# First feed-forward groups in plain blocks, down products one piece behind, weight splits in another order

## The chip, the cores and the metric

One core of a Trainium2 chip runs the whole program. The metric is the device time in microseconds (us) of one launch; the kernel before takes 2778.4 us, the median of three runs between 2775.4 and 2781.34. The core has five engines with a queue of their own each: PE (TensorE, matrix products; its weight loads are listed as PEld), DVE (VectorE), ACT (ScalarE), POOL (GpSimd) and SP (SyncE, which here issues most DMAs). An engine takes its instructions in the order in which they are written; between engines only semaphores order them.

## The reference

One step of a one-layer streaming encoder on 1072 tokens of width 1024: 16 meta tokens, 1024 prompt frames and 32 frames of a running stream. Cut to what matters here:

```python
def swiglu(x, wg, wu, wd):
    return (jax.nn.silu(x @ wg) * (x @ wu)) @ wd
def ffn_step(h, g, b, wg, wu, wd):
    return layer_norm(ALPHA * h + 0.5 * swiglu(h, wg, wu, wd), g, b)
```

The layer is: `ffn_step`, then a mixer (sparse attention beside a gated recurrence, HGRN2), whose two outputs go through projections, are gated by sigmoids, added and multiplied by `w_out`, then `layer_norm`, then a second `ffn_step`. The hidden width is 2816. All is float32.

## The kernel before

**Products.** A float32 product is made of three fp32r products: an operand is split into a head (`hi`, a rounded copy) and a rest (`lo`, what the copy left), and `hi*hi + hi*lo + lo*hi` is summed in a PSUM bank. So every weight tile and every token operand is split first: a copy on ACT, a subtraction on POOL (weights, lines 419 and 423) or DVE (token operands). Tokens lie along the free axis in 4 pieces of 268.

**Phases.** The front loads and transposes the tokens, runs the first feed-forward (FFN1) and starts its norm. Then come the input projections (`ixp`), an indexer, the mixers, and the back: the mixers' output, its norm, the second feed-forward (FFN2), the last norm. Each phase writes, for each engine, a list of its instructions by hand; the order of work is that order, and the semaphores.

**A feed-forward** goes through 11 groups of 256 hidden columns. For each of gate (u = 0) and up (u = 1) a group forms a 2x2 block product in 7 block products instead of 8 (sums of blocks take the place of the eighth): `product(i, u, o, s)` with o = 0 to 6 and s = 0, 1 (two halves of the tokens), 12 matmuls each, 336 in a group; then 32 `down` products of 6 matmuls, 192 in a group. Two halves share the PSUM banks of a u: product o = 3 adds to a bank that a later one reuses, so product o = 4 waits until ACT has copied out what o = 3 left there (`u2_copy`, line 561, one copy for each s), o = 5 until ACT's copy of o = 2 (`d2_copy`, line 557) is made, and so on:

```python
if o >= 2:
    pe.wait_ge({2: self.d0, 3: self.c11, 4: self.u2, 5: self.d2, 6: self.c22}[o], ...)
```

The weights of a group arrive in three DMAs of 1 MB: gate, up, down. The raw down weights (`raw_dn`) share the memory of the raw gate and up weights, so SP issues the down load (line 395) only when POOL has made the rest of the last up operand, number 13:

```python
sp.wait_ge(self.wlo_done, i * self.OPERANDS + 14)
self.load_down(sp, i)
```

18 operands of a group pass through 6 slots; ACT splits operands 14 to 17 out of the down weights. `act_up` (line 645) writes ACT's order for u = 1, `dve_up` (line 730) DVE's: sums of the parts, the gate times the up part (line 594), then the rest of the hidden operand (line 602), for which ACT makes the head (line 598). The first group of each feed-forward has an order of its own (`START`), since its token operands come out of the load or the norm before.

**Norms** run a piece at a time: mean by PE over DVE's sums, `centre` on DVE, squares on ACT, variance by PE, deviation on ACT, a reciprocal and `scale` on DVE, `shift` on ACT.

**The mixers' output** goes over four pairs of 128-column tiles. For a pair and a piece there are two `up` products (24 matmuls each for the two sources), DVE gates and adds them to a `mix` operand, and 8 `down` products of 6 matmuls are added to y. Weights of `w_a`, `w_b` (up) and `w_out` (down) come through one raw buffer each (lines 2507 and 2517), split by ACT (2543, 2552) and POOL (2626, 2631). SP reads the gates (line 2503) and y (2526) back from HBM at the start.

Of the kernel before, what the change touches and what calls it, by code (L numbers as in the profile page):

```python
# [23 lines left out]
P = 128  # L24
# [120 lines left out]
class Load:  # L145
# [3 lines left out]
    def __init__(self, c, dram, banks):  # L149
        self.c, self.dram = c, dram  # L150
        rows = [(c.HID_HI, 4), (c.H_LO + 13824, 5)]
# [4 lines left out]
        self.turned, self.y_done = c.sem("ld_turned"), c.sem("ld_y")  # L156
# [14 lines left out]
    def turn(self, pe, t):  # L171
# [4 lines left out]
        if t >= 2:  # L176
            pe.wait_ge(self.y_done, t - 1)
# [5 lines left out]
    def copies(self, act, t):  # L183
        t0, n = TT[t]
        act.wait_ge(self.turned, t + 1)
        for q in range(2):
            ins = act.activation(self.c.y[:, 4 * q:4 * q + 4, t0:t0 + n],
                                 self.psT[t % 2][q][:].rearrange("p (k t) -> p k t", k=4)[:, :, 0:n], ACT.Copy)
        ins.then_inc(self.y_done, 1)


class Norm:
# [74 lines left out]

    def heads(self, act, n):
        for q in range(2):
            self.shift(act, n, q)  # L270
            act.wait_ge(self.shifted, KD * n + 4 * q + 4)
            act.activation(self.cols(self.c.h_hi, n, 4 * q, 4 * q + 4), self.cols(self.c.y, n, 4 * q, 4 * q + 4),
                           ACT.Copy).then_inc(self.hi_done, 1)
# [13 lines left out]
    def centre(self, dve, n):  # L287
        dve.wait_ge(self.mean_mm, n + 1)
        for q in range(2):
            y = self.cols(self.c.y, n, 4 * q, 4 * q + 4)  # L290
            dve.tensor_tensor(y, y, self.bank(n).unsqueeze(1).broadcast_to([P, 4, PW]), ALU.subtract).then_inc(self.centred, 1)

    def scale(self, dve, n):
        dve.wait_ge(self.sd_done, n + 1)
        dve.reciprocal(self.rstd[:], self.sd[:]).then_inc(self.rstd_done, 1)
        dve.wait_ge(self.rstd_done, n + 1)
        dve.wait_ge(self.centred, 2 * n + 2)
        dve.wait_ge(self.sq_done, 4 * n + 4)
        for q in range(2):
            y = self.cols(self.c.y, n, 4 * q, 4 * q + 4)  # L300
            dve.tensor_tensor(y, y, self.rstd[:].unsqueeze(1).broadcast_to([P, 4, PW]), ALU.mult).then_inc(self.scaled, 1)


class Ffn:
# [10 lines left out]

    LAST = GROUPS - 1
    STEADY = [(o, s) for o in range(7) for s in range(2)]
    START = [(0, 0), (1, 0), (2, 0), (3, 0), (4, 0), (5, 0), (0, 1), (1, 1), (2, 1), (3, 1), (6, 0), (4, 1), (5, 1), (6, 1)]
    SLOTS, OPERANDS, RESULTS = 6, 18, 60
    BLOCKS = {"11": (0, 0), "22": (1, 1), "21": (1, 0), "12": (0, 1)}  # L320
# [4 lines left out]
    def __init__(self, c, st, dram, name):  # L325
# [10 lines left out]
        place = lambda o, half: c.X_OPS + size * ((8 + 2 * o if o < 3 else 2 * (o - 3)) + half)  # L336
# [6 lines left out]
        (self.raw_in, self.added, self.whi_done, self.wlo_done, self.mm, self.d0, self.c11, self.d2, self.u2, self.c22, self.c21, self.silu_done,  # L343
         self.prod_done, self.hhi_done, self.hid_done, self.y_done, self.xsum_done, self.xhi_done) = (
            sem(n) for n in ("raw_in", "added", "whi", "wlo", "mm", "d0", "c11", "d2", "u2", "c22", "c21", "silu", "prod", "hhi", "hid",
                             "y", "xsum", "xhi0"))
        self.xhi_done = [self.xhi_done, sem("xhi1")]
        self.xlo_done = [sem(f"xlo{o}") for o in range(7)]
# [3 lines left out]
    def after(self, u, o, s, start=False):  # L352

        order = self.START if start and u == 0 else self.STEADY
        return 14 * u + order.index((o, s)) + 1

    def at(self, i, u, o, s):

        return i * self.RESULTS + self.after(u, o, s, isinstance(i, int) and i == 0)

    def consumed(self, i, idx):

        if idx < 14:
            u, o = divmod(idx, 7)
            return i * self.RESULTS + max(self.after(u, o, s, isinstance(i, int) and i == 0) for s in range(2))
        return i * self.RESULTS + (28 + 8 * (idx - 13))

    def slot_free(self, eng, i, idx):

        if idx >= self.SLOTS:  # L370
            eng.wait_ge(self.mm, self.consumed(i, idx - self.SLOTS))
        elif not (isinstance(i, int) and i == 0):
            eng.wait_ge(self.mm, (i - 1) * self.RESULTS + (28 + 8 * (idx - 1) if idx >= 2 else 26 + 2 * idx))
# [11 lines left out]
    def operand(self, t, idx):  # L385
        return t[idx % self.SLOTS][:].rearrange("p (k m) -> p k m", m=256 if idx >= 14 else P)

# [9 lines left out]
    def loads(self, sp):  # L397

        def rest(i):
            sp.wait_ge(self.wlo_done, i * self.OPERANDS + 7)  # L400
            self.load_up(sp, i, 1)
            sp.wait_ge(self.wlo_done, i * self.OPERANDS + 14)
            self.load_down(sp, i)
        rest(0)
        with sp.Fori(1, GROUPS) as i:
            sp.wait_ge(self.wlo_done, i * self.OPERANDS)
            self.load_up(sp, i, 0)
            rest(i)
# [3 lines left out]
    def split(self, act, i, idx):  # L412

        u = min(idx // 7, 2)
        act.wait_ge(self.raw_in, (i * 3 + (u + 1)) * 16)
        if idx < 14 and idx % 7 in (2, 3, 4, 6):
            act.wait_ge(self.added, i * 8 + (4 * u + {2: 1, 4: 2, 3: 3, 6: 4}[idx % 7]))
        self.slot_free(act, i, idx)
        act.activation(self.operand(self.w_hi, idx), self.source(idx), ACT.Copy).then_inc(self.whi_done, 1)  # L419

    def rest(self, pool, i, idx):
        pool.wait_ge(self.whi_done, i * self.OPERANDS + (idx + 1))
        pool.tensor_tensor(self.operand(self.w_lo, idx), self.source(idx), self.operand(self.w_hi, idx).bitcast(F32),  # L423
                           ALU.subtract).then_inc(self.wlo_done, 1)

    def add(self, dve, i, u, k):

        a11, a12, a21, a22 = (self.raw[:, h:h + 4, j * P:(j + 1) * P] for h, j in ((0, 0), (4, 0), (0, 1), (4, 1)))
        base = i * 8 + 4 * u
        if k == 0:  # L430
            dve.wait_ge(self.raw_in, (i * 3 + (u + 1)) * 16)
            self.slot_free(dve, i, 7 * u + 2)
            ins = dve.tensor_tensor(self.source(7 * u + 2), a11, a21, ALU.subtract)
        else:
            dve.wait_ge(self.added, base + k)
            if k == 1:
# [2462 lines left out]
```

## Time and profile before

| what | value |
|---|---|
| median of three runs | 2778.4 us (2775.4 to 2781.34) |
| the profiled execution | 2786.36 us, its span 2784.7 us |
| instructions | 51434 |
| PE busy | 2568.4 us, 92% of the span |
| granted TensorE clock, mean over the span | 0.963 of full speed |

The profile is of one execution, whose time is 8 us above the median. Busy is the time in which an engine worked; idle time of PE counts where nothing else could have been late in its place. The granted clock is the share of 2.4 GHz that TensorE ran at: 1.00 is full, 0.50 is its lower level of 1.2 GHz.

### The profile page before, as it was taken

How to read it: one execution, taken by the hardware profiler on the slowest of the kernel's cores; microseconds unless marked ns; L12 is line 12 of the kernel's file. 1: busy time of each engine (PE TensorE's matmuls, PEld its weight loads, DVE VectorE, ACT ScalarE, POOL GpSimd, SP SyncE). 2: the span in 40 equal slices, each digit the busy share in tenths (PEclk: the TensorE clock that was granted, in tenths of full speed). 3: DMA queues.
4: the chain of work that ended last, by engine and by line, in shares of the span. 5: the costliest groups of instructions: out<-in, count | busy, mean ns of one | idle time of the engine just before them, and what ended most of it. 6: DMA issues, size and time to landing. Idle time of an engine off the chain costs nothing. (4 is left out here: it accounts for less than half of the span.)

```text
span 2784.7 us, 51434 instructions
## 1 busy us (share of the span) xinstructions
PE 2568.4 (92%) x18756; PEld 2497.5 (90%) x18756; DVE 1633.1 (59%) x3541; ACT 978.3 (35%) x1954; POOL 786.2 (28%) x538
## 2 busy tenths in 40 slices
PE   5999999999989999999989886988689999999996
PEld 5999999999978789999978776988689999999995
DVE  4545545555465689999456664565664444554547
ACT  5333333333254552222445563001433333333332
POOL 3433333333311012222112211111143333333333
PEclk7999999999999999999999888999799999999998
DMA  2111111111112012222120004221011111111112
GB/s 94 46 46 45 51 55 45 46 60 45 48 48 74 24 28 72 94 93 87 53 95 2 9 1 141 71 71 39 1 46 46 49 56 45 45 45 45 45 53 86
DMA packets 148286, 149.36 MB, mean 54 GB/s; under 512 B 20753, under 2 KB 135025, under 8 KB 148161
## 3 DMA queue, kind: packets, MB, share of 16 engines
q1 hardware_dynamic: 144704, 134.48, 15.4%
q10 hardware_dynamic: 3456, 13.17, 1.2%
q8 instruction: 83, 1.36, 0.2%
q14 instruction: 43, 0.34, 0.0%
HBM read 123.82 MB, written 23.79 MB: 53 GB/s over the span
## 5 line engine op out<-in xcount | busy, mean ns | idle before, releaser
L504 PE MATMUL ffn_ps<-ffn_xh,ffn_wh 128*128 128x268 f32 x2464 | 712.2, 289 | 42.8 <-DVE ffn_xl L481 20.3
L505 PE MATMUL ffn_ps<-ffn_xl,ffn_wh 128*128 128x268 f32 x2464 | 709.8, 288 | 0.0
L506 PE MATMUL ffn_ps<-ffn_xh,ffn_wl 128*128 128x268 f32 x2464 | 709.7, 288 | 0.0
L423 POOL TENSOR_TENSOR ffn_wl<-ffn_raw,ffn_wh 128x512 fp32r<-128x512 f32 x264 | 348.8, 1340 | 648.7 <-ACT ffn_wh L419 648.7
L504 PEld LDWEIGHTS ffn_ps<-ffn_xh,ffn_wh 128*128 128x128 f32 x2464 | 470.1, 191 | 46.5 <-issue 46.3
L505 PEld LDWEIGHTS ffn_ps<-ffn_xl,ffn_wh 128*128 128x128 f32 x2464 | 469.6, 191 | 0.1
L506 PEld LDWEIGHTS ffn_ps<-ffn_xh,ffn_wl 128*128 128x128 f32 x2464 | 469.4, 190 | 0.0
L72 PE MATMUL ffn_ps<-ffn_hid_hi,ffn_wh 128*128 128x268 f32 x1408 | 407.5, 289 | 28.0 <-DVE ffn_hid_lo L602 20.2
L73 PE MATMUL ffn_ps<-ffn_hid_lo,ffn_wh 128*128 128x268 f32 x1408 | 405.6, 288 | 0.0
L74 PE MATMUL ffn_ps<-ffn_hid_hi,ffn_wl 128*128 128x268 f32 x1408 | 403.7, 287 | 0.0
L72 PE MATMUL ixp_ps<-h_hi,ixp_hi 128*128 128x384 f32 (+1 forms) x1032 | 340.2, 330 | 10.4 <-POOL ixp_lo L1109 3.9
L616 DVE TENSOR_TENSOR y<-y,ffn_ps 128x268 f32<-128x268 f32 x640 | 265.4, 431 | 140.4 <-PE ffn_ps L74 140.0
L73 PE MATMUL ixp_ps<-h_lo,ixp_hi 128*128 128x384 f32 (+1 forms) x1032 | 337.6, 327 | 0.0
L74 PE MATMUL ixp_ps<-h_hi,ixp_lo 128*128 128x384 f32 (+1 forms) x1032 | 336.9, 326 | 0.0
L72 PEld LDWEIGHTS ffn_ps<-ffn_hid_hi,ffn_wh 128*128 128x128 f32 x1408 | 267.1, 190 | 33.4 <-issue 23.8
L74 PEld LDWEIGHTS ffn_ps<-ffn_hid_hi,ffn_wl 128*128 128x128 f32 x1408 | 267.8, 190 | 0.0
L73 PEld LDWEIGHTS ffn_ps<-ffn_hid_lo,ffn_wh 128*128 128x128 f32 x1408 | 266.5, 189 | 0.2
L1109 POOL TENSOR_TENSOR ixp_lo<-ixp_raw,ixp_hi 128x1024 fp32r<-128x1024 f32 x43 | 112.5, 2618 | 513.1 <-ACT ixp_hi L1104 513.1
L419 ACT ACTIVATE ffn_wh<-ffn_raw 128x512 fp32r<-128x512 f32 x264 | 154.1, 624 | 247.2 <-DVE ffn_raw L440 120.1
L72 PEld LDWEIGHTS ixp_ps<-h_hi,ixp_hi 128*128 128x128 f32 x1032 | 195.9, 190 | 11.5 <-issue 7.1
L73 PEld LDWEIGHTS ixp_ps<-h_lo,ixp_hi 128*128 128x128 f32 x1032 | 196.3, 190 | 0.1
L74 PEld LDWEIGHTS ixp_ps<-h_hi,ixp_lo 128*128 128x128 f32 x1032 | 195.9, 190 | 0.0
(318 smaller groups left out, 4304.2 us busy)
## 6 DMA issues: line engine op xcount, KB each, us to landing
ffn_raw<-in_ffn_wg SPq DMA_DIRECT2D x22, 1024.0 KB, 5.1
ffn_raw<-in_ffn_wu SPq DMA_DIRECT2D x22, 1024.0 KB, 5.2
ffn_raw_dn<-in_ffn_wd SPq DMA_DIRECT2D x22, 1024.0 KB, 4.8
ixp_raw<-in_w_in SPq DMA_DIRECT2D x39, 512.0 KB, 3.6
spill<-y ACTq DMA_DIRECT2D x24, 536.0 KB, 2.7
mo_sig<-spill SPq DMA_DIRECT2D x64, 134.0 KB, 3.1
y_spill<-y SPq DMA_DIRECT2D x4, 1072.0 KB, 5.3
y<-y_spill SPq DMA_DIRECT2D x4, 1072.0 KB, 9.1
```

The lines of the kernel that those rows point to most:

```text
L72: pe.matmul(out, w_hi, x_hi, start=first, stop=False)
L73: pe.matmul(out, w_hi, x_lo, start=False, stop=False)
L74: return pe.matmul(out, w_lo, x_hi, start=False, stop=last)
L419: act.activation(self.operand(self.w_hi, idx), self.source(idx), ACT.Copy).then_inc(self.whi_done, 1)
L423: pool.tensor_tensor(self.operand(self.w_lo, idx), self.source(idx), self.operand(self.w_hi, idx).bitcast(F32), ALU.subtract).then_inc(sel ...
L504: pe.matmul(out, hi[:, k, :], x_hi[:, k, :], start=k == 0 and o in (0, 1, 2), stop=False, skip_group_check=True)
L505: pe.matmul(out, hi[:, k, :], x_lo[:, k, :], start=False, stop=False, skip_group_check=True)
L506: mm = pe.matmul(out, lo[:, k, :], x_hi[:, k, :], start=False, stop=k == 3, skip_group_check=True)
L616: dve.tensor_tensor(y, y, self.ps[x % 4][:, 0:w], ALU.add).then_inc(self.y_done, 1)
L1109: pool.tensor_tensor(self.lo[b], self.raw[:, n % 2], self.hi[b].bitcast(F32), ALU.subtract).then_inc(self.lo_done, 1)
```

## The change

**Both feed-forwards, first group.** The gate and up products of group 0 are formed in 8 plain blocks (24 matmuls each) for each of gate and up, 384 matmuls in place of 336. They need the 12 plain weight operands and, piece by piece, the plain token operands, but no sums of blocks; the sums that the later groups use are made later. At the start of FFN1 ACT copies the transposed tokens' lower half and DVE the upper.

**Every group, ACT and DVE for u = 1.** In `act_up` the splits of the down weights stand further ahead; in `dve_up` the rest of a "21" block directly follows its product.

**Mixers' output.** Two raw buffers take up and down weights in turn (`WEIGHTS`); six `up` products run before the first `down`, and a `down` stands one piece behind the `up` of its piece; POOL makes two of the operand rests.

**Norms.** Centre and scale are written for each half (q) of a piece, the reciprocal apart (`invert`). At the end of FFN1 steps of the norm stand inside the last sums, and scale(2), centre(3) ahead of the operands' rests of the projections.

```diff
     def act_up(self, act, i):
...
         self.hid_head(act, i, "11", 0)
         self.hid_head(act, i, "11", 1)
+        self.split(act, i, 14)
         self.d2_copy(act, i, 1, 0)
         self.d2_copy(act, i, 1, 1)
+        self.split(act, i, 15)
         self.u2_copy(act, i, 1, 0)
         self.u2_copy(act, i, 1, 1)
-        self.split(act, i, 14)
-        self.split(act, i, 15)
+        self.split(act, i, 16)
         self.hid_head(act, i, "22", 0)
-        self.hid_head(act, i, "22", 1)
-        self.split(act, i, 16)
         self.split(act, i, 17)
+        self.hid_head(act, i, "22", 1)
...
     def dve_up(self, dve, i):
...
                 self.prod(dve, i, b, s)
-            for s in range(2):
-                self.hid_rest(dve, i, b, s)
+                if b == "21":
+                    self.hid_rest(dve, i, b, s)
+            if b != "21":
+                for s in range(2):
+                    self.hid_rest(dve, i, b, s)
...
+    def plain(self, pe, u, x):
+        piece, j = divmod(x, 2)
+        if u == 0 and j == 0:
+            pe.wait_ge(self.plain_lo, 2 * piece + 2)
+        if piece == 0:
+            pe.wait_ge(self.wlo_done, 4 * u + 2 * j + 2)
+        if x >= 4:
+            pe.wait_ge((self.silu_done, self.prod_done)[u], x - 3)
...
+                mm = product3(pe, out, hi[:, k, :], lo[:, k, :], x_hi[:, k, :], x_lo[:, k, :], half + k == 0, half == 1 and k == 3)
...
-        for x, (o, s) in enumerate(f.START):
-            f.product(pe, 0, 0, o, s)
-            if x == 3:
-                norm.variance(pe, NP - 1)
-        f.pe_up(pe, 0, 1)
+        pe.wait_ge(y_done, DOWNS * i + KD * 3)
+        norm.mean(pe, 2)
+        pe.wait_ge(mul_done, 2 * UPS * PAIRS)
+        f.plain(pe, 0, 0)
+        down(i, 3)
+        f.plain(pe, 0, 1)
+        norm.variance(pe, 2)
+        pe.wait_ge(y_done, DOWNS * PAIRS)
+        norm.mean(pe, 3)
+        f.plain(pe, 0, 2)
+        norm.variance(pe, 3)
+        for x in range(3, 8):
+            f.plain(pe, 0, x)
+        for x in range(8):
+            f.plain(pe, 1, x)
...
+        for x in range(6):
+            up(0, x)
+        down(0, 0)
+        down(0, 1)
```

ACT in the last group of FFN1, for u = 1. Before, `d2_copy` and `u2_copy` (lines 557 and 561) come directly before the first two splits of the down weights (`ffn_raw_dn`, operands 14 and 15):

```order
L598 ACTIVATE ffn_hid_hi<-ffn_up 128x268 [waits ffn1_prod] x2
L557 ACTIVATE ffn_up<-ffn_ps 128x268 [waits ffn1_mm] x2
L561 ACTIVATE ffn_up<-ffn_ps 128x268 [waits ffn1_mm] x2
L419 ACTIVATE ffn_wh_58<-ffn_raw_dn 128x512 [waits ffn1_mm,ffn1_raw_in]
L419 ACTIVATE ffn_wh_59<-ffn_raw_dn 128x512 [waits ffn1_mm,ffn1_raw_in]
L598 ACTIVATE ffn_hid_hi<-ffn_up 128x268 [waits ffn1_prod] x2
```

Of the change (line 669 is `d2_copy`, 673 `u2_copy`, 452 the split, 710 the hidden operand's head):

```order
L710 ACTIVATE ffn_hid_hi<-ffn_up 128x268 [waits ffn1_prod] x2
L452 ACTIVATE ffn_wh_58<-ffn_raw_dn 128x512 [waits ffn1_mm,ffn1_raw_in]
L669 ACTIVATE ffn_up<-ffn_ps 128x268 [waits ffn1_mm] x2
L452 ACTIVATE ffn_wh_59<-ffn_raw_dn 128x512 [waits ffn1_mm,ffn1_raw_in]
L673 ACTIVATE ffn_up<-ffn_ps 128x268 [waits ffn1_mm] x2
L452 ACTIVATE ffn_wh_60<-ffn_raw_dn 128x512 [waits ffn1_mm,ffn1_raw_in]
L710 ACTIVATE ffn_hid_hi<-ffn_up 128x268 [waits ffn1_prod]
```

Operand 14 has moved from behind the four copies to ahead of them, operand 15 between the pairs; both wait for the down load (`ffn1_raw_in`).

SP at the start of the mixers' output. Before, the second down weight (line 2517) stands behind all the gates (2503) and all of y (2526), of which these are the last piece's:

```order
L2503 DMA mo_sig_13949<-spill 128x268
L2503 DMA mo_sig_13950<-spill 128x268
L2503 DMA mo_sig_13951<-spill 128x268
L2503 DMA mo_sig_13952<-spill 128x268
L2526 DMA y<-y_spill 128x8x268
L2517 DMA mo_dn_raw<-in_w_out 128x1024 [waits ffn1_y]
```

Of the change, from the start of the phase (the name in a wait is that of a semaphore that is used again here for POOL's rests):

```order
L2641 DMA mo_raw_13891<-in_w_a_proj 128x4x128
L2641 DMA mo_raw_13891<-in_w_b_proj 128x4x128
L2643 DMA mo_raw_13892<-in_w_out 128x1024
L2629 DMA mo_sig_13899<-spill 128x268
L2629 DMA mo_sig_13900<-spill 128x268
L2629 DMA mo_sig_13901<-spill 128x268
L2629 DMA mo_sig_13902<-spill 128x268
L2643 DMA mo_raw_13891<-in_w_out 128x1024 [waits ffn1_prod]
L2657 DMA y<-y_spill 128x8x268
```

The second down weight has moved behind the first piece's four gates, into the buffer of the first up weight; y and the other gates stand behind it.

DVE where the projections start, behind FFN1. Before (`h_lo` is the projections' operand rest, 295 the reciprocal, 301 scale, 291 centre):

```order
L283 TENSOR_TENSOR h_lo<-y,h_hi 128x4x268 x4
L295 RECIPROCAL ln_rstd<-ln_sd 128x268
L301 TENSOR_TENSOR y<-y,ln_rstd 128x4x268 x2
L291 TENSOR_TENSOR y<-y,ffn_ps 128x4x268 x2
L283 TENSOR_TENSOR h_lo<-y,h_hi 128x4x268 x2
```

Of the change (297 the rest, 310 the reciprocal, 317 scale, 304 centre):

```order
L317 TENSOR_TENSOR y<-y,ln_rstd 128x4x268 x2
L304 TENSOR_TENSOR y<-y,ffn_ps 128x4x268 x2
L297 TENSOR_TENSOR h_lo<-y,h_hi 128x4x268 x4
L310 RECIPROCAL ln_rstd<-ln_sd 128x268
L317 TENSOR_TENSOR y<-y,ln_rstd 128x4x268 x2
```

Scale(2) and centre(3) have moved ahead of four rests, and the first reciprocal ahead of the phase.

## Rows read from the trace of the kernel before

**Rows 1.** Busy time of two engines, from the page: engine, us (share) and instructions.
```profile
PE 2568.4 (92%) x18756; PEld 2497.5 (90%) x18756; DVE 1633.1 (59%) x3541; ACT 978.3 (35%) x1954; POOL 786.2 (28%) x538
```

**Rows 2.** Waits of PE over the span: line, releaser, us in total, times, longest.
```profile
PE ffn_ps L72 <- POOL mo_dn_lo L2631: 24.4, 4, 17.5
PE ffn_ps L504 <- DVE ffn_xl L481: 20.3, 5, 6.8
PE ffn_ps L72 <- DVE ffn_hid_lo L602: 20.2, 22, 2.9
PE ffn_ps L72 <- DVE y L616: 7.8, 2, 4.5
```

**Rows 3.** Windows: us, busy of PE, PEld, DVE, ACT, POOL (x), PEclk, DMA, GB/s.
```profile
0.00:94.20 94.20, 62.38 (x408) 59.74 (x408) 50.57 (x48) 44.78 (x78) 42.97 (x29) 0.84 0.23 81
118.02:159.54 41.52, 41.52 (x338) 41.30 (x336) 15.98 (x27) 17.28 (x38) 17.35 (x13) 1.00 0.15 51
755.50:869.00 113.50, 105.65 (x608) 98.22 (x608) 56.42 (x65) 47.43 (x79) 11.49 (x4) 0.95 0.19 58
1702.80:1732.00 29.20, 11.74 (x72) 11.50 (x72) 15.37 (x22) 9.10 (x9) 7.06 (x3) 0.68 0.96 285
1732.00:1895.00 163.00, 146.47 (x1152) 144.62 (x1152) 93.77 (x211) 12.74 (x12) 26.45 (x16) 0.99 0.26 77
1895.00:2062.40 167.40, 129.13 (x778) 118.47 (x777) 100.69 (x130) 64.08 (x112) 40.89 (x24) 0.87 0.06 20
```

**Rows 4.** Timeline of ACT, group 1: start, us, operation [idle before <-releaser].
```profile
149.24 0.40 ACT L561 ACTIVATE ffn_up<-ffn_ps 128x268 f32<-128x268 f32 x1 [1.08 <-PE ffn_ps L506]
150.72 0.39 ACT L561 ACTIVATE ffn_up<-ffn_ps 128x268 f32<-128x268 f32 x1 [1.08 <-PE ffn_ps L506]
152.01 1.16 ACT L419 ACTIVATE ffn_wh<-ffn_raw_dn 128x512 fp32r<-128x512 f32 x2 [0.89 <-DMA ffn_raw_dn<-in_ffn_wd]
```

**Rows 5.** Timeline of SP, the same stretch.
```profile
147.22 0.37 SPq L395 DMA_DIRECT2D ffn_raw_dn<-in_ffn_wd  x1
```

**Rows 6.** Tile ffn_raw_dn, whole span: durations and landing times of its loads.
```profile
L419 ACT ACTIVATE ffn_wh<-ffn_raw_dn x88: 613/617/637, 86.3 to 2720.5; 128x512 fp32r<-128x512 f32 x88
DMA to landing us min/median/max: 4.7/4.8/7.6
```

**Rows 7.** Timeline of ACT, two copies and six operand heads of group 0.
```profile
75.66 0.66 ACT L547 ACTIVATE ffn_up<-ffn_ps 128x268 f32<-128x268 f32 x2
41.62 3.08 ACT L472 ACTIVATE ffn_xh<-y 128x1072 fp32r<-128x1072 f32 x3
```

**Rows 8.** Windows of 10 us, each beginning at an idle time of PE.
```profile
804.19:814.19 10.00, 6.76 (x29) 5.85 (x29) 8.26 (x12) 5.87 (x10) 0.00 (x0) 0.83 0.32 110
869.01:879.01 10.00, 6.12 (x19) 6.12 (x20) 8.36 (x8) 9.82 (x17) 4.79 (x2) 0.66 0.35 101
1034.34:1044.34 10.00, 6.63 (x42) 6.66 (x43) 9.51 (x26) 5.71 (x9) 2.41 (x1) 1.00 0.18 38
```

**Rows 9.** Timeline of PE, its first product of the feed-forward.
```profile
16.75 0.56 PE L504 MATMUL ffn_ps<-ffn_xh,ffn_wh 128*128 128x268 f32 x1 [6.80 <-DVE ffn_xl L481]
```

**Rows 10.** Timeline of DVE, norm steps and operand rests at the projections' start.
```profile
815.58 1.82 DVE L295 RECIPROCAL ln_rstd<-ln_sd 128x268 f32<-128x268 f32 x1
817.43 2.46 DVE L301 TENSOR_TENSOR y<-y,ln_rstd 128x1072 f32<-128x1072 f32 x2
846.41 1.27 DVE L283 TENSOR_TENSOR h_lo<-y,h_hi 128x1072 fp32r<-128x1072 f32 x1 [1.86 <-ACT h_hi L272]
```

**Rows 11.** Timeline of SP, second load of a down weight.
```profile
1725.11 0.33 SPq L2517 DMA_DIRECT2D mo_dn_raw<-in_w_out  x1
```

**Rows 12.** Timeline of PE, idle times before down products of the mixers' output.
```profile
1762.33 0.39 PE L72 MATMUL ffn_ps<-mo_mix_hi,mo_dn_hi 128*128 128x268 f32 x1 [1.69 <-DVE y L2761]
1770.78 0.39 PE L72 MATMUL ffn_ps<-mo_mix_hi,mo_dn_hi 128*128 128x268 f32 x1 [2.25 <-DVE mo_mix_lo L2749]
```

More of the change, by code:

```diff
@@ L767, in _ @@
             ld.load(sp, t)
-        f.load_up(sp, 0, 0)
+        for j in range(2):
+            f.load_first(sp, j)
         for t in range(3, 9):
@@ L775, in _ @@
         ld.identity(pool)
-        for idx in range(6):
-            f.rest(pool, 0, idx)
-        pool.wait_ge(ld.turned, 9)
+        for idx in range(4):
+            f.plain_split_rest(pool, idx)
         f.pool_start(pool)
@@ L1571, in _ @@
     def _(pe):
-        norm.variance(pe, 2)
         pe.wait_ge(f.y_done, 32 * GROUPS)
@@ L2564, in _ @@
                 split_up(t + 3)
-        for idx in range(3):
-            f.split(act, 0, idx)
+        for idx in range(4):
+            f.plain_split(act, idx)
         norm.squares(act, 0)
         norm.deviation(act, 0)
-        for q in range(2):
-            norm.shift(act, 0, q)
-        for idx in range(3, 5):
-            f.split(act, 0, idx)
-        norm.squares(act, 1)
+        norm.shift(act, 0, 0)
+        norm.shift(act, 0, 1)
+        norm.squares(act, 1, range(2))
+        act.wait_ge(up_mm, UPS * PAIRS)
@@ L2574, in _ @@
+        act.wait_ge(norm.shifted, KD)
+        f.plain_heads(act, 0)
+        norm.squares(act, 1, range(2, 4))
         norm.deviation(act, 1)
-        f.split(act, 0, 5)
-        for q in range(2):
-            norm.shift(act, 1, q)
+        norm.shift(act, 1, 0)
+        norm.shift(act, 1, 1)
         norm.squares(act, 2, range(2))
+        act.wait_ge(norm.shifted, 2 * KD)
+        f.plain_heads(act, 1)
+        norm.squares(act, 2, range(2, 4))
+        norm.deviation(act, 2)
         act.wait_ge(dn_mm, DOWNS * PAIRS)
-        act.wait_ge(norm.shifted, 2 * KD)
@@ L2613, in _ @@
-        act.wait_ge(norm.shifted, 4 * KD)
-        f.x_head(act, 1, 6)
-        f.act_start_end(act)
+        f.plain_silu(act, 0)
+        f.plain_silu(act, 1)
+        norm.shift(act, 2, 0)
+        norm.shift(act, 2, 1)
+        norm.squares(act, 3, range(2))
+        act.wait_ge(norm.shifted, 3 * KD)
+        f.plain_heads(act, 2)
+        norm.squares(act, 3, range(2, 4))
+        norm.deviation(act, 3)
+        f.plain_silu(act, 2)
+        f.plain_silu(act, 3)
+        norm.shift(act, 3, 0)
@@ new lines, in _ @@
+        norm.shift(act, 3, 1)
+        act.wait_ge(norm.shifted, 4 * KD)
+        f.plain_heads(act, 3)
+        f.plain_split(act, 4)
+        f.plain_split(act, 5)
+        f.plain_silu(act, 4)
+        f.plain_silu(act, 5)
+        for k in range(3):
+            f.x_head(act, 0, k)
+        f.plain_silu(act, 6)
+        f.plain_split(act, 6)
+        f.plain_split(act, 7)
+        f.plain_silu(act, 7)
+        for k in range(3):
+            f.x_head(act, 1, k)
+        f.act_start_up(act)
@@ L2642, in _ @@
                 ln.constants(pool)
-        for idx in range(6):
-            f.rest(pool, 0, idx)
+        for idx in range(4):
+            f.plain_split_rest(pool, idx)
         f.pool_start(pool)
@@ L2789, in _ @@
+        mix(0, 1)
+        operand_rest(dve, 3, 0)
+        mix(0, 2)
+        mix(0, 3)
+        for i in range(PAIRS - 1):
+            sums(i, 0)
+            mix(i, 4)
+            mix(i, 5)
+            sums(i, 1)
+            mix(i, 6)
+            mix(i, 7)
+            sums(i, 2)
+            mix(i + 1, 0)
+            sums(i, 3)
+            for x in range(1, 4):
+                mix(i + 1, x)
         i = PAIRS - 1
-        mix(i, 0)
-        mix(i, 1)
-        mix(i, 2)
         sums(i, 0)
-        mix(i, 3)
@@ L2829, in _ @@
-        f.x_sums(dve, 1)
-        f.x_rest(dve, 1, 2)
-        f.c11_sum(dve, 0, 0, 1)
-        f.x_rest(dve, 1, 3)
-        f.dve_start_end(dve)
+        norm.invert(dve, 0)
+        mix(i, 6)
+        norm.scale(dve, 0, 0)
+        norm.scale(dve, 0, 1)
+        norm.centre(dve, 1, 0)
+        norm.centre(dve, 1, 1)
+        mix(i, 7)
+        sums(i, 2)
+        f.plain_rests(dve, 0)
+        norm.invert(dve, 1)
+        norm.scale(dve, 1, 0)
+        norm.scale(dve, 1, 1)
+        norm.centre(dve, 2, 0)
@@ new lines, in _ @@
+        norm.centre(dve, 2, 1)
+        sums(i, 3)
+        f.plain_rests(dve, 1)
+        norm.invert(dve, 2)
+        norm.scale(dve, 2, 0)
+        norm.scale(dve, 2, 1)
+        norm.centre(dve, 3, 0)
+        norm.centre(dve, 3, 1)
+        f.plain_rests(dve, 2)
+        norm.invert(dve, 3)
+        norm.scale(dve, 3, 0)
+        norm.scale(dve, 3, 1)
+        dve.wait_ge(norm.shifted, 2 * KD)
+        f.x_sums(dve, 0, range(3))
+        f.plain_rests(dve, 3)
+        dve.wait_ge(norm.shifted, 4 * KD)
@@ L2834, in _ @@
+        f.x_sums(dve, 1, range(3))
+        for s in range(2):
+            for k in range(2):
+                f.x_rest(dve, s, k)
+        f.dve_start_up(dve)
         f.dve_middle(dve)
```

718 lines of the change are left out of this document (375 added, 343 removed).

## The prediction

> **What bounds the kernel now.** I read the page's first part, PE's waits, the windows by stage, and then each stage's timelines. PE is busy for 2568.4 of 2784.7 us, 92%, ACT for 35% [rows 1]: the reader is to see that only PE's time counts, its work and its waits. The waits that name the edited code [rows 2] are POOL's rests of the down weights of the mixers' output (24.4 us, one of them 17.5), token rests of the feed-forward (20.3), the hidden rest that a group's down products wait for (20.2 in 22 times) and y (7.8). By stage [rows 3], the ordinary group is full: 336 products of group 1 take 41.52 us at clock 1.00, 0.1236 each, PE never idle. The starts are not: to the first down product of FFN1 PE works for 62.4 of 94.2 us, at the start of the mixers' output for 11.7 of 29.2, and from the last pair to FFN2's first down product for 129.1 of 167.4. So the ends of the change pull apart: starts with something to win, which come once, and an ordinary group without slack, which comes 20 times (groups 1 to 10 of both feed-forwards).
>
> **The ordinary group: a stall.** Look at ACT in group 1 [rows 4]. Its two u2 copies start at 149.24 and 150.72, each as soon as PE has finished the product; the split of operand 14 starts at 152.01 after 0.89 us idle, and what ended that is the DMA of the down weights. SP issued it at 147.22 [rows 5], and landing takes 4.8 us in the median [rows 6]: 152.0. Its issue waits for POOL's rest of operand 13, which the change doesn't move. So the weights can't be there earlier; but after the change the d2 and u2 copies stand behind splits 14 and 15 on ACT's queue. PE waits for the first u2 copy before product (4,0), which starts now when (3,1) ends, just before 150.7.
>
> What is queued behind the waiting split: one split, two d2 copies, another split, the first u2 copy. Two splits take 1.16 and one 0.62, so each further one 0.54; two copies take 0.66 and one 0.40, so each 0.27 [rows 4, 7]. 152.01 + 0.54 + 2 x 0.27 + 0.54 + 0.40 makes 154.0, with the hand-over 154.1: PE is idle for 3.4 us where it isn't now. The 20 groups run the same code with a landing of 4.7 at the least [rows 6], and group 1's split comes a little early among them; I take 3.5 each.
>
> Something is given back: the down products wait 0.8 for the hidden rest now (20.2 less the longest of 2.9, over 21 times [rows 2]). After the stall DVE has caught up with all that lies before (4,0), its rest of a "21" block comes sooner by the new order, and the six products left take 8.9 us (72 x 0.1236): I count the 0.8 as gone.
>
> PE also pays with its clock. What a stop of this size costs can be read at seven idle times of 2.9 to 3.9 us elsewhere; three stand in [rows 8]. The window's length less PE's busy time is the stop, and the clock tells what follows. From 804.19 it is 0.83, 3.4 us at 1.2 GHz, 1.7 lost; from 869.01 it is 0.66, so all 6.1 busy us run at 1.2 GHz and 3.0 are lost; from 1034.34 it is 1.00, nothing lost. Of the seven, three are like the first, three like the second and one like the third: (3 x 1.7 + 3 x 3.0) / 7 = 2.0.
>
> The Trainium skill speaks against the change here more sharply than the trace: "TensorE: Matmul & The Clock Gate", section "HAM oscillation — how this bites in real kernels", says that a product loop with a wait between bursts starts slow again after "Every single" one. By it all 20 groups would pay, at the 2.35 us of the six that fell, 20 x (3.5 + 2.35 - 0.8) = 101; the trace has six of seven.
>
> Sum: 20 x (3.5 + 2.0 - 0.8) = **94 us lost**. Bounds: 54 if no clock falls, 114 if each costs 3.0.
>
> **FFN1's start: 14 us won.** PE's first product starts at 16.75 [rows 9], after a token rest; the plain blocks need no sums, so I leave that start. The first down product is at 94.2 [rows 3]. After: 16.75 + 384 x 0.1236 = 64.2, with 48 transposes still to come at the same price 6 us more. Then ACT: six operand heads of the later sums stand ahead of splits 6 and 7, and three such heads take 3.08 [rows 7]; some of these 6 us is covered by plain blocks of 24 x 0.1236 = 3.0, and I take 4.3. Clock after the load's idle time and after this stop: 5. That makes 79.6. Since 32 us of this stage are idle now and the chain is mine, 10 to 19.
>
> **FFN1's end and the projections' start: 3 us lost.** 755.5 to 869.0 holds 105.65 busy of 113.5 [rows 3]. The waits for y there (the 4.5 of 787.9 among them [rows 2]) should go, since the mean stands further from its sums. But DVE now does scale(2) and centre(3), 2.46 each as in the rows of before, in front of the rests of pieces 1 and 2, four of 1.27 [rows 10]; the projections' first product of a piece waits for these rests, so about 4.9 with 2 of clock come on the path, and one rest stands inside FFN1's last sums, which PE's down banks wait for. I take -3, between -9 and +4.
>
> **Mixers' output: 29 won.** PE's longest wait, 17.5, ends with the rest of the second down weight, which SP issues at 1725.11 [rows 2, 11], behind 23 loads with the DMA at 0.96 of its time [rows 3]. In the change it is issued behind the first four gates. Then the chain is DVE's: rests of two pieces and two mixes, then split and rest of two down weights, which I follow to about 1724, 8 before now's 1732; and three up products are done by then that are done later now, 3 x 24 x 0.1236 = 8.9. So 16 (13 to 17). The stall moves to those weights' splits. The three pairs that follow take 163.0 for 1152 products, 146.47 busy [rows 3]: 16.5 idle, seen at 1762.33 and 1770.78 as waits for y and for a mix [rows 12], each in front of a down product. One piece further back, both are earlier; ACT's and POOL's splits through two shared buffers stay. I take 13 of the 16.5 (5 to 15).
>
> **Last pair and FFN2's start: 30 won.** 167.4 us with 129.1 busy at clock 0.87 [rows 3]. At 1.00 the work would be 129.1 x 0.87 = 112, and with 48 products more 118. What remains is the last piece's norm, from the last sum to the rests: centre 2.46, reciprocal 1.82, scale 2.46, two rests 2.5 [rows 10], and squares, variance, deviation, shift and heads of ACT and PE, about 8 as their like: 17. Beside it lie plain blocks 2 to 5, 11.9. The 5 left, variances that hold PE up twice for about 3, and the clock after them make 13 to 14: 131 to 132, so 35. I take 30, as a hand-made chain is rather too short (18 to 36).
>
> **Sum.** Gains 14 - 3 + 16 + 13 + 30 = 70, between 43 and 85. Against the 94 it is +24: 2786.4 + 24 = 2810 in the profiled execution's own time, which lies 8 above the median; against that 2778.4 + 24 = **2802**.
>
> **Rivals.**
> A. *The stall comes, the clock stays.* As from 1034.34, the one of seven [rows 8]. Loss 20 x (3.5 - 0.8) = 54, less 70: -16, 2762. It decides where the clock's mean cost per group is under 0.8 (3.5 - 2.7); at six falls of seven that is unlikely, yet all seven stand beside other work than a feed-forward's middle.
> B. *No stall.* The copies pass the waiting split, or the weights are there. Then 20 x 0.8 + 70 = 86 are won: 2692. Against it: the split waits 0.89 for the DMA already [rows 4], 1.4 us later than its new place would let it start, and no row shows ACT taking instructions in another order. The Trainium skill, "Perfetto Trace Analysis", section "Tensor Engine Instruction (MATMUL, LD_WEIGHTS)", calls ACT strict FIFO; no row here tests it.
> C. *The starts give half.* The norm's chain bounds PE as before, whatever the products are, and the mixers' pairs stay bound by their splits. For it: the waits behind these steps are of DVE and ACT work [rows 2], which is as much as before. Gains 35: 2778.4 + 94 - 35 = 2837.
>
> **How the numbers follow.** The forecast gets 0.70 (its own range 2783 to 2830), A 0.13, B 0.05, C 0.12. A measurement of this kernel can't tell less than 0.2%, 5.6 us, from no change. Faster by more: B, most of A (0.11) and the forecast's edge (0.03), 0.19. Within: 0.02 of A and 0.06 of the forecast, 0.08. Slower: 0.73. The range, 2764 to 2834, holds most of the forecast, two thirds of A and half of C.
>
> **What the changed profile would show.** In each of the 20 groups an idle time of PE of some 3.5 us in front of product (4,0), ended by ACT's u2 copy, with ACT idle before split 14 until the DMA lands; a clock below 1.00 behind most of them; no more waits for the hidden rest in front of the down products. First down products at about 80 and 1724 in place of 94.2 and 1732, FFN2's about 30 sooner against the last pair's start. The forecast is wrong if (4,0) follows (3,1) at once, if the clock stays at 1.00 behind the stops, or if the starts keep their idle times.

## The result, and the profile after

The changed kernel takes 2826.6 us in the median of four runs (2811.9 to 2838.1), the one before 2776.9 in four: 1.0176 times as long, 95% interval 1.012 to 1.0232. Forecast were 2802 and a range from 2764 to 2834. Its profiled execution spans 2818.2 us, 33.5 more than the one before; by that difference the terms are compared here. The four runs differ more than those of before do, and their mean clocks, 0.945 to 0.955, go with them: the longest run has the lowest clock.

PE's waits after the change; columns as in [rows 2], and the line names are the changed file's (608 is the first matmul of `product`, 673 `u2_copy`, 297 the projections' operand rest):

```profile
PE ffn_ps L608 <- ACT ffn_up L673: 73.0, 20, 4.8
PE ffn_ps L72 <- DVE ffn_xl L544: 9.8, 2, 7.2
PE ixp_ps L72 <- DVE h_lo L297: 6.6, 1, 6.6
PE ffn_ps L72 <- POOL ffn_wl L477: 5.4, 1, 5.4
```

The first row wasn't there before: 20 waits for the u2 copy, 3.65 on average, one in each ordinary group. Of [rows 2] the token rests have halved, and the waits for the hidden rest in front of the down products and for the second down weight of the mixers' output are gone.

Windows of both kernels, columns as in [rows 3], cut at the first down product of group 0, at that of group 10, at the first product of the mixers' output, and at the two like ones of FFN2. After:

```profile
0.00:79.69 79.69, 61.77 (x456) 61.07 (x457) 42.92 (x41) 34.38 (x52) 23.71 (x19) 0.91 0.28 95
79.69:794.82 715.13, 677.32 (x5282) 675.02 (x5281) 320.26 (x679) 211.90 (x461) 241.25 (x186) 0.96 0.14 46
794.82:1746.01 951.19, 881.76 (x5527) 831.52 (x5525) 658.61 (x1680) 404.99 (x804) 165.15 (x97) 0.95 0.16 50
1746.01:2044.74 298.73, 276.89 (x2048) 267.81 (x2049) 204.09 (x345) 80.62 (x118) 64.16 (x33) 0.98 0.26 81
2044.74:2758.59 713.85, 678.12 (x5283) 675.39 (x5282) 320.13 (x679) 211.62 (x461) 241.22 (x184) 0.96 0.14 46
```

Before (its first stage is in [rows 3]):

```profile
94.20:755.52 661.32, 653.22 (x5280) 651.07 (x5280) 335.04 (x680) 213.42 (x461) 240.63 (x182) 1.00 0.15 50
755.52:1702.77 947.25, 877.76 (x5524) 827.87 (x5524) 657.68 (x1680) 405.01 (x803) 166.19 (x97) 0.95 0.16 50
1702.77:2062.38 359.61, 287.35 (x2001) 274.60 (x2001) 209.87 (x363) 85.90 (x133) 74.40 (x41) 0.91 0.22 67
2062.38:2725.26 662.88, 654.87 (x5280) 652.73 (x5280) 335.41 (x680) 213.90 (x461) 240.84 (x180) 1.00 0.15 49
```

| stage | forecast | measured |
|---|---|---|
| FFN1's start | -14 | -14.5 |
| 20 ordinary groups | +94 | +53.8 and +51.0 |
| FFN1's end to the mixers' output | +3 | +3.9 |
| mixers' output and FFN2's start | -29 - 30 | -60.9 |

In the two rows of ordinary groups PE is busy 47.4 us longer for the same products, which is the clock, and idle 57.4 longer (37.8 and 35.7 against 8.1 and 8.0). One group of the changed kernel, on ACT:

```profile
202.39 0.43 ACT L710 ACTIVATE ffn_hid_hi<-ffn_up 128x268 fp32r<-128x268 f32 x1 [1.02 <-DVE ffn_up L706]
208.65 0.63 ACT L452 ACTIVATE ffn_wh<-ffn_raw_dn 128x512 fp32r<-128x512 f32 x1 [5.84 <-DMA ffn_raw_dn<-in_ffn_wd]
209.19 0.66 ACT L669 ACTIVATE ffn_up<-ffn_ps 128x268 f32<-128x268 f32 x2
209.74 0.63 ACT L452 ACTIVATE ffn_wh<-ffn_raw_dn 128x512 fp32r<-128x512 f32 x1
210.26 0.68 ACT L673 ACTIVATE ffn_up<-ffn_ps 128x268 f32<-128x268 f32 x2
```

and on PE, where the row's last words are what ended the stop:

```profile
210.79 0.36 PE L608 MATMUL ffn_ps<-ffn_xh,ffn_wh 128*128 128x268 f32 x1 [3.65 <-ACT ffn_up L673]
```

ACT stands for 5.84 us in front of split 14; when the weights land, the two d2 copies, split 15 and the u2 copies follow without a pause, and PE starts 2.14 after the split, where the sum had 2.1. That is the chain of the forecast, link by link.

### The profile page after: what moved, and what is told of

It reads as the page before. It is cut to its first block and busy times, and to the rows that moved or that the text cites. A ratio compares the mean times of both kernels' runs of the same rounds, so it can differ in the third digit from the quotient of the medians.

```text
span 2818.2 us, 51579 instructions
## 1 busy us (share of the span) xinstructions
PE 2610.2 (93%) x18852; PEld 2543.9 (90%) x18852; DVE 1590.4 (56%) x3514; ACT 958.9 (34%) x1915; POOL 756.7 (27%) x526
## 5 line engine op out<-in xcount | busy, mean ns | idle before, releaser
L608 PE MATMUL ffn_ps<-ffn_xh,ffn_wh 128*128 128x268 f32 x2240 | 665.0, 297 | 73.0 <-ACT ffn_up L673 73.0
L609 PE MATMUL ffn_ps<-ffn_xl,ffn_wh 128*128 128x268 f32 x2240 | 661.4, 295 | 0.0
L610 PE MATMUL ffn_ps<-ffn_xh,ffn_wl 128*128 128x268 f32 x2240 | 660.5, 295 | 0.0
L608 PEld LDWEIGHTS ffn_ps<-ffn_xh,ffn_wh 128*128 128x128 f32 x2240 | 444.7, 199 | 76.8 <-POOL ffn_wl L456 76.8
L456 POOL TENSOR_TENSOR ffn_wl<-ffn_raw,ffn_wh 128x512 fp32r<-128x512 f32 x240 | 313.3, 1322 | 548.1 <-ACT ffn_wh L452 548.1
L609 PEld LDWEIGHTS ffn_ps<-ffn_xl,ffn_wh 128*128 128x128 f32 x2240 | 444.3, 198 | 0.0
L610 PEld LDWEIGHTS ffn_ps<-ffn_xh,ffn_wl 128*128 128x128 f32 x2240 | 443.1, 198 | 0.0
L452 ACT ACTIVATE ffn_wh<-ffn_raw 128x512 fp32r<-128x512 f32 x240 | 139.7, 623 | 188.2 <-DVE ffn_raw L493 105.7
```

Of the source, the lines that this page charges most:

```text
L452: act.activation(self.operand(self.w_hi, idx, idx >= 14), self.source(idx), ACT.Copy).then_inc(self.whi_done, 1)
L456: pool.tensor_tensor(self.operand(self.w_lo, idx, idx >= 14), self.source(idx), self.operand(self.w_hi, idx, idx >= 14).bitcast(F32), ALU. ...
L608: pe.matmul(out, hi[:, k, :], x_hi[:, k, :], start=k == 0 and o in (0, 1, 2), stop=False, skip_group_check=True)
L609: pe.matmul(out, hi[:, k, :], x_lo[:, k, :], start=False, stop=False, skip_group_check=True)
L610: mm = pe.matmul(out, lo[:, k, :], x_hi[:, k, :], start=False, stop=k == 3, skip_group_check=True)
```

## The experiments

**Is it the order on ACT, and that alone?** The first kernel is the changed one with the two splits put back behind the copies; the second the one before with only this edit.

```diff
         self.hid_head(act, i, "11", 1)
-        self.split(act, i, 14)
         self.d2_copy(act, i, 1, 0)
         self.d2_copy(act, i, 1, 1)
-        self.split(act, i, 15)
         self.u2_copy(act, i, 1, 0)
         self.u2_copy(act, i, 1, 1)
+        self.split(act, i, 14)
+        self.split(act, i, 15)
...
```

> The changed kernel with ACT's old order for u = 1 (splits 14 and 15 behind the copies), all else as changed. Theory (the waiting split holds the copies up): no stop in front of product (4,0), clock 1.00 in the 20 ordinary groups, each 65.3 to 66.1 us in place of 71.4; 2818 less 105 to 122 in the profiled execution, a median of 2700 to 2720. Rival (the stop belongs to the new DVE order or to the plain first groups): it stays, 2800 to 2830.

> The kernel before with the new ACT order for u = 1 alone. Theory: the same 20 stops of about 3.6 us and a clock that falls behind each; the groups go from 66.1 to 71.4, the time from 2777 to about 2882 (2860 to 2900). Rival (the loss needs the other parts): 2770 to 2785. If the clock stays: 2777 + 20 x 2.8 = 2833.

Put back: 2729.1 us, 0.9812 (0.9781 to 0.9843) of the kernel before; groups at clock 1.00, no wait for the u2 copy. It is 9 above the expected range: the groups take 66.8, not 66.1, and the waits for the hidden rest are more than before:

```profile
PE ffn_ps L72 <- DVE ffn_hid_lo L714: 24.4, 38, 1.3
```

The edit alone in the kernel before: 2899.1, 1.0417 (1.0386 to 1.0448), +120. The window of its ten groups of FFN1, and the longest of its rows of waits:

```profile
98.09:814.80 716.71, 680.05 (x5282) 678.16 (x5281) 319.85 (x681) 212.08 (x460) 234.03 (x182) 0.95 0.14 45
```

```profile
PE ffn_ps L504 <- ACT ffn_up L561: 82.2, 22, 4.5
```

Here group 0 of each feed-forward stops too (22 waits), since it has the same order. The loss needs nothing of the rest of the change.

**Is it the DMA, or the splits' own time?** The changed kernel without the down loads of groups 1 to 10; the splits read the shared memory as it lies:

```diff
-            sp.wait_ge(self.wlo_done, self.weights(i, 14))
-            self.load_down(sp, i)
...
-            return self.raw_dn[:, :, 256 * q:256 * (q + 1)]
+            return self.raw[:, 2 * (idx - 14):2 * (idx - 14) + 2, :]
...
```

> The changed kernel with its new order, but from group 1 on the down weights aren't loaded: their splits read what lies in the shared memory (that load is left out, so the numbers aren't the reference's). Theory (only the wait for the DMA holds the copies up): no stop in front of (4,0), groups of 65.3 to 66.1, 2700 to 2720. Rival (the splits themselves in front of the copies cost, 1.2 us): stops of about 1 us and groups of 66.5 to 67, 2725 to 2735.

2691.8 us (2688.9 to 2699.0), 8 below the expected range; no stop in front of (4,0), groups of 65.3. So the splits' own time in front of the copies costs PE nothing: what the order costs is the wait for the load.

**How long must a stop be for the clock to fall?** Split 14 alone ahead, and split 14 between the d2 and u2 copies, both in the changed kernel with 15 to 17 as before:

```diff
         self.split(act, i, 14)
         self.d2_copy(act, i, 1, 0)
         self.d2_copy(act, i, 1, 1)
-        self.split(act, i, 15)
         self.u2_copy(act, i, 1, 0)
         self.u2_copy(act, i, 1, 1)
+        self.split(act, i, 15)
...
```

```diff
-        self.split(act, i, 14)
         self.d2_copy(act, i, 1, 0)
         self.d2_copy(act, i, 1, 1)
-        self.split(act, i, 15)
+        self.split(act, i, 14)
         self.u2_copy(act, i, 1, 0)
         self.u2_copy(act, i, 1, 1)
+        self.split(act, i, 15)
...
```

> The changed kernel, but only split 14 stands ahead of the copies, 15 to 17 as before. Theory: one split fewer in front of the first u2 copy, stops of 3.1 us in place of 3.6. If each stop still makes the clock fall: groups of 71, time 2805 to 2825. If the clock's fall depends on the stop's length and is gone at 3.1: groups of 68.4, 2760.

> The changed kernel with split 14 between the d2 copies and the u2 copies. Theory: two copies and one split fewer in front of the first u2 copy than in the change, stops of 2.4 us. With the clock falling behind each: groups of 70, time near 2795. Without: groups of 67.7, time near 2745.

2796.0 and 2781.5. With the next experiment, the load in halves, five stops stand side by side; the mean stop is the wait's total over 20, a group counts as fallen when its window has a granted clock below 1.00. Each row is one profiled execution; that of split 14 between took 2769.5 us where the median is 2781.5, so its count may be low:

| kernel | mean stop, us | groups with the clock fallen | of these, at 0.95 | mean group, us |
|---|---|---|---|---|
| order put back (hidden rest, longest in a group) | 0.7 | 0 of 20 | 0 | 66.8 |
| split 14 between | 2.61 | 11 | 1 | 69.3 |
| split 14 ahead | 3.24 | 17 | 6 | 70.7 |
| changed, load in halves | 3.28 | 18 | 3 | 70.2 |
| changed | 3.65 | 20 | 16 | 71.4 |

Windows of the kernel with split 14 between, two neighbouring groups, each from one first down product to the next; the granted clock is what sets them apart:

```profile
290.29:358.70 68.41, 65.59 (x531) 65.18 (x529) 32.30 (x69) 21.18 (x46) 23.50 (x18) 1.00 0.14 46
358.70:428.73 70.03, 67.15 (x531) 66.74 (x530) 32.54 (x69) 21.20 (x47) 23.50 (x18) 0.98 0.14 45
```

The falls come in two depths. At 0.98 PE is busy 1.6 us longer than at 1.00 (67.15 against 65.59); at 0.95, as in 16 groups of the changed kernel, it is 2.4 in the mean. Two groups of the changed kernel:

```profile
79.69:150.64 70.95, 66.98 (x530) 66.61 (x529) 32.52 (x67) 22.17 (x47) 30.55 (x22) 0.98 0.17 55
221.27:292.74 71.47, 67.92 (x530) 67.66 (x529) 31.96 (x68) 21.11 (x47) 23.40 (x18) 0.95 0.13 44
```

So neither "each stop" nor "gone at 3.1" holds: from kernel to kernel the share of groups whose clock falls grows with the mean stop. Within one kernel the length alone doesn't decide: with the load in halves the two groups that keep the clock have stops of 3.45 and 3.53 us, and a stop of 2.83 is followed by a fall. What decides for a single stop isn't shown.

**Does the landing set the stop?** The changed kernel with the down load in two halves, the first issued one rest sooner (the shared memory's first half is free then; split 12 also waits for the last sum):

```diff
+            sp.wait_ge(self.wlo_done, self.weights(i, 13))
+            wd = self.wd.rearrange("p (g j) d -> p g j d", j=2)
+            sp.dma_start(self.raw_dn[:, 0:1, :], wd[:, bass.ts(i, 1), 0, :]).then_inc(self.raw_in, 16)
             sp.wait_ge(self.wlo_done, self.weights(i, 14))
-            self.load_down(sp, i)
+            sp.dma_start(self.raw_dn[:, 1:2, :], wd[:, bass.ts(i, 1), 1, :]).then_inc(self.raw_in, 16)
...
```

> The changed kernel as it is, its new order too, with the down load in two halves. Theory (the stop in front of (4,0) is as long as the landing sets it): split 14 about 1.2 sooner, stops of 2.3 to 2.4 in place of 3.6, the clock falling behind about half of them as with stops of 2.5; 2765 to 2790. Rival (the stop has another cause): 2800 to 2830.

2792.9, stops of 3.28: neither number. In one group SP issues at 202.60 and 204.05, and ACT's split starts at 208.83, 4.78 after the second issue. SP's timeline, then ACT's:

```profile
202.60 0.34 SPq L443 DMA_DIRECT2D ffn_raw_dn<-in_ffn_wd  x1
204.05 0.35 SPq L445 DMA_DIRECT2D ffn_raw_dn<-in_ffn_wd  x1
```

```profile
208.83 0.63 ACT L457 ACTIVATE ffn_wh<-ffn_raw_dn 128x512 fp32r<-128x512 f32 x1 [5.64 <-DMA ffn_raw_dn<-in_ffn_wd]
```

Issue to landing of the first halves (line 443), of the second halves (445), and of the whole loads in the changed kernel (429):

```profile
DMA to landing us min/median/max: 3.2/3.5/3.7
DMA to landing us min/median/max: 4.1/4.5/5.0
DMA to landing us min/median/max: 4.7/4.8/6.2
```

The expected 1.2 us of gain were wrong: a half load lands in 3.5 us when it is issued first, but the half that split 14 has to wait for takes 4.5, only 0.3 less than the whole, and the mean stop is 0.37 shorter. So the stop follows the landing; why the second half takes longer than the first isn't shown.

**The new DVE order.** With ACT's order put back the groups were 0.7 too long. Here `dve_up` is put back too:

```diff
-                if b == "21":
-                    self.hid_rest(dve, i, b, s)
-            if b != "21":
-                for s in range(2):
-                    self.hid_rest(dve, i, b, s)
+            for s in range(2):
+                self.hid_rest(dve, i, b, s)
```

> The changed kernel with the old order for u = 1 on ACT and on DVE. With ACT's order alone put back the ordinary groups took 66.8 us and waited 0.74 for a hidden rest 1.7 us into the down products, beside some 0.55 in front of them; before they took 66.1. Theory (the new DVE order, a rest behind each '21' product, costs that): groups of 66.1 again, a median of 2729 - 14 = 2715 (2705 to 2722). Rival (it is the plain first group or the token sums made later): 66.8 and 2729 stay.

2712.1, 0.9751 (0.9736 to 0.9765), groups of 66.1, one wait in each:

```profile
PE ffn_ps L72 <- DVE ffn_hid_lo L714: 16.0, 20, 0.8
```

The profiled execution took 2735.9; what it is longer by than the median lies behind FFN1, not in the groups. So the new DVE order costs 0.7 a group by itself: the second "21" product stands behind a rest that waits for ACT's head. In the changed kernel no such wait is left but one of 0.2, so there the stop hides it.

**Two edits of the starts,** on top of both old orders: piece 1's rests first where the projections start, and the second down weight last in SP's queue.

```diff
+        norm.rests(dve, 1)
         norm.scale(dve, 2, 0)
...
         norm.centre(dve, 3, 1)
-        norm.rests(dve, 1)
```

```diff
-                    if n == 0:
-                        load(2)
...
             if t == 0:
+                load(2)
                 norm.load(sp, dram)
```

> Both old orders for u = 1, and where the projections start DVE makes the operand rests of piece 1 ahead of scale(2) and centre(3). Theory (the projections' first product waits 6.6 us for rests that stand behind these 4.9 us): that wait shrinks to about 2 and the clock behind it stays, 5 to 8 us less than with both orders back alone, 2707 to 2711. Rival (pieces 2 and 3 are late instead, since their norm steps now come 2.5 later): no difference, 2715.

> Both old orders for u = 1, and the second down weight of the mixers' output is again loaded behind all gates and y. Theory (its place in SP's queue sets the first down product): the first down product 29 to 30 us after the phase's start in place of 24 to 27, the time 3 to 8 above that with both orders back alone, 2718 to 2723. Rival (the two operand rests on POOL and the six up products ahead did it): no difference, 2715.

Rests first: the wait is 1.8 in place of 6.6, the time 2711.0, 0.9748 (0.973 to 0.9766): no difference that can be told from both orders back. A few us can't be seen in this stage: from the first down product of group 10 to the first product of the mixers' output, two kernels that don't differ there (second weight late, both orders back) took 941.7 and 965.4 us in their profiled executions, at clocks of 0.96 and 0.93:

```profile
742.46:1684.14 941.68, 872.14 (x5525) 825.80 (x5525) 657.90 (x1680) 404.68 (x804) 165.78 (x97) 0.96 0.17 51
740.93:1706.36 965.43, 895.30 (x5524) 844.57 (x5524) 658.45 (x1680) 404.85 (x804) 165.18 (x97) 0.93 0.16 49
```

Second weight late: a wait is back,

```profile
PE ffn_ps L72 <- POOL mo_dn_lo L2760: 4.2, 1, 4.2
```

but of 4.2 us, not 17.5 [rows 2]; 2716.2, 0.9779 (0.9756 to 0.9801), so at most a few us, not told apart from none. Most of that wait went by what else was changed there (six up products first, two rests on POOL); which of the two wasn't tried.

**A version that beats both.** What is left is the 0.8 for the hidden rest. In the kernel before, DVE's product took 1.57 us beside POOL's rest of operand 14, and another 1.00 beside the next one (timelines of group 1, DVE and then POOL):

```profile
152.74 1.57 DVE L594 TENSOR_TENSOR ffn_up<-ffn_gate,ffn_up 128x268 f32<-128x268 f32 x1
154.75 1.00 DVE L594 TENSOR_TENSOR ffn_up<-ffn_gate,ffn_up 128x268 f32<-128x268 f32 x1
```

```profile
152.72 2.73 POOL L423 TENSOR_TENSOR ffn_wl<-ffn_raw_dn,ffn_wh 128x512 fp32r<-128x512 f32 x2 [5.68 <-ACT ffn_wh L419]
```

The edit spreads the splits, and with them POOL's rests, out behind the copies; it is made on top of both old orders and the rests first:

```diff
         self.u2_copy(act, i, 1, 1)
         self.split(act, i, 14)
-        self.split(act, i, 15)
         self.hid_head(act, i, "22", 0)
         self.hid_head(act, i, "22", 1)
-        self.split(act, i, 16)
-        self.split(act, i, 17)
         self.hid_head(act, i, "21", 0)
         self.hid_head(act, i, "21", 1)
+        self.split(act, i, 15)
         self.hid_head(act, i, "12", 0)
         self.hid_head(act, i, "12", 1)
+        self.split(act, i, 16)
+        self.split(act, i, 17)
```

> The kernel with both old orders and the rests of piece 1 first, but for u = 1 ACT's order behind split 14 is: heads of '22' and '21', split 15, heads of '12', splits 16 and 17. Theory (the 0.8 us that each group still waits for a hidden rest comes of DVE's products, which take 1.57 and 1.26 in place of 0.45 us while POOL makes rests 14 to 17): with these rests spread over the down products the wait goes to 0 to 0.3, 2711 less 10 to 16 is 2695 to 2701. Rival (DVE's chain is long by its own work): no difference, 2711. Rival (the rests or the next group's load come too late): above 2715.

> The kernel with both old orders and the rests of piece 1 first, with the down load in two halves, the first issued when POOL's rest 12 is made, the second at rest 13 as before; half the bytes should land in 3.6 us in place of 4.8. Theory (split 14 waits for the landing): split 14 some 0.9 sooner, held then by the u2 copies, and the wait for the hidden rest shorter by up to 0.8; 2695 to 2707. Rival (DVE's chain starts with product (4,0), not with the split): no difference, 2711.

> The two edits, the spread splits and the load in halves, together. Theory: no wait for the hidden rest, groups of 65.3, 2692 to 2700. Rival (one of them alone does it all): the time of the better of the two alone.

Spread: 2695.7, 0.9715 (0.9691 to 0.9738). Ten groups hold PE without a gap, 651.18 busy of 651.35:

```profile
79.97:731.32 651.35, 651.18 (x5283) 650.80 (x5281) 316.38 (x681) 215.12 (x460) 238.49 (x182) 1.00 0.16 50
```

The expectation holds: no group waits for its hidden rest. But it isn't the "22" products that became shorter. In the kernel that this one differs from by the spreading alone (rests first) they already take 0.44; the two hidden rests behind them take 2.98 together, beside POOL's four rests. ACT's order isn't what held them up: it then stands idle for 2.86 until DVE has made the next product (timelines of its second ordinary group, DVE, POOL and ACT):

```profile
206.70 0.44 DVE L706 TENSOR_TENSOR ffn_up<-ffn_gate,ffn_up 128x268 f32<-128x268 f32 x1
207.06 2.98 DVE L714 TENSOR_TENSOR ffn_hid_lo<-ffn_up,ffn_hid_hi 128x268 fp32r<-128x268 f32 x2
205.39 5.79 POOL L456 TENSOR_TENSOR ffn_wl<-ffn_raw_dn,ffn_wh 128x512 fp32r<-128x512 f32 x4 [5.87 <-ACT ffn_wh L452]
211.51 0.43 ACT L710 ACTIVATE ffn_hid_hi<-ffn_up 128x268 fp32r<-128x268 f32 x1 [2.86 <-DVE ffn_up L706]
```

With the splits spread, POOL makes one rest and then stands still, and the same two hidden rests take 1.01 (DVE and POOL):

```profile
205.72 1.01 DVE L714 TENSOR_TENSOR ffn_hid_lo<-ffn_up,ffn_hid_hi 128x268 fp32r<-128x268 f32 x2
204.05 1.43 POOL L456 TENSOR_TENSOR ffn_wl<-ffn_raw_dn,ffn_wh 128x512 fp32r<-128x512 f32 x1 [5.85 <-ACT ffn_wh L452]
```

Halves alone: 2702.0, 0.9725 (0.9708 to 0.9743), the wait for the hidden rest 10.1 in 17 times. Both: 2690.0, 0.967 (0.9649 to 0.9692), 2 below the expected range and 3.3% faster than before; against spreading alone the intervals just touch, and the groups are no shorter (65.2 against 65.1 in the mean), so what the halves add isn't shown.

## Why the prediction was right, step by step

- **The stall** was right in place, cause and size: 3.65 each against 3.5, and taking the DMA away took it away.
- **The clock** was under-sized: 47.4 us over 20 groups is 2.4 each, where seven stops elsewhere gave 2.0. The six of them that fell gave 2.35, so the mean cost of a fall was right and their number was not: all 20 fell, not six of seven. This makes 7 of the 11 us by which the ordinary groups came to +104.8 and not +94; the longer stops make 3. By the "Every single" of the Trainium skill ("TensorE: Matmul & The Clock Gate", section "HAM oscillation — how this bites in real kernels") it was 101. The Trainium skill says it there of a loop whose waits last some 3 to 5 us. At 3.65 us the trace agrees with it (20 of 20), at 3.24 not quite (17); the stops of 2.61, of which 11 of 20 were followed by a fall, are shorter than those waits.
- **The 0.8 given back** came as forecast but for one of the two reasons only. The stop gave DVE time; the new order of its rests, which the prediction counted in favour, costs 0.7 a group where no stop hides it.
- **FFN1's start** is right to 0.5 us, and the stop in front of the first down products is there, 5.4 against 4.3 (the terms of that sum make 79.5, not 79.6).
- **FFN1's end** agrees to 1 us, but that is luck as far as can be told: the same stage differs by far more between executions (941.7 and 965.4 above, from one and the same code). The wait is real, 6.6 us of the projections' first product for rests behind scale(2) and centre(3), 4.9 and the clock by the sum; that it lengthens the whole isn't shown, since with the rests first the wait shrank to 1.8 and the time stayed.
- **Mixers' output and FFN2's start**: 60.9 against 59, by errors that cancel. Windows of the changed kernel, cut at the first down product of the mixers' output and where as many of the mixers' products are done as in the one before at 1895:

```profile
1746.01:1769.57 23.56, 21.26 (x144) 20.43 (x145) 20.08 (x25) 8.50 (x9) 13.01 (x5) 0.89 0.93 300
1769.57:1916.61 147.04, 138.34 (x1084) 137.09 (x1083) 95.56 (x204) 12.40 (x12) 28.69 (x15) 0.98 0.31 94
1916.61:2044.74 128.13, 117.30 (x824) 110.30 (x824) 88.46 (x117) 59.72 (x97) 22.46 (x14) 1.00 0.08 26
```

Beside the like windows of [rows 3], and with the 72 products that are done sooner now counted at 0.1236, the gains are 14.5, 7.1 and 39.3 where the sum had 16, 13 and 30. The middle pairs still wait 8.7 us for y. The last part lies outside its own range of 18 to 36: PE's work is 117.3 at clock 1.00, as worked out (118), so the working's own 35 was nearer than the 30 taken. The reason given for the 16, the second down weight's place in SP's queue, is the weak one: put back, it restores a wait of 4.2 in place of 17.5. The total was right, that part of its working is not shown.

- **The range of the gains**, 43 to 85, is narrower than its parts' own bounds add up to (37 to 91); the prediction gives no reason for it.
- **Rivals.** A (the clock stays) fell with the 20 clock falls; B (no stall) with the 73.0; C (half the gains) with the stages. In medians the loss is 49.7, twice the forecast's 24; in the two profiled executions 33.5. That is 9.5 over the forecast, and the groups alone are 10.8 over theirs. The rest of the medians' difference lies between runs: the changed kernel's profiled execution took 6.7 us less than its median, that of before 9.5 more than its own.

## What to carry to other kernels

An instruction that waits for a transfer is as dear as everything behind it on its queue: before moving it ahead, look for what ended its wait, and when. If that is a DMA that can't be issued sooner, the move buys nothing and hands its wait to whoever needs the instructions it was moved past; multiply by the loop's count before adding up what the starts gain. And count a stop of PE with the clock behind it: here 3.65 us of stop cost 2.4 more. A sum that comes out right can hold errors that cancel: check it stage by stage.

## What the hardware showed that was not expected

- The clock's answer is graded from kernel to kernel: behind mean stops of 0.7, 2.61, 3.24, 3.28 and 3.65 us it fell in 0, 11, 17, 18 and 20 of 20 groups, and a fall cost PE 1.6 us in the groups at 0.98 and 2.4 in those at 0.95. For a single stop the length doesn't decide (3.53 without a fall, 2.83 with one).
- Two DVE rests took 2.98 us beside POOL's subtractions and 1.01 with POOL idle, and in the kernel before products took 1.57 and 1.00 beside them; but a product of the same kind took 0.44 within such a stretch (at 206.70). What decides isn't shown.
- A first half of a load landed in 3.5 us, the second half, issued 1.45 us behind it, in 4.5, the whole load in 4.8.
